# A float32 four-layer forward pass: the last steps of the third layer's input stage and the first of its out projection in another order

**Trace summary.** One profiled execution on the slowest core, in us unless ns is written; L12 is line 12 of the kernel. 1 busy time (PEld: TensorE's weight loads), 2 busy tenths in 40 slices (PEclk: granted clock), 3 DMA queues, 4 the chain that ended last, 5 costly groups with the idle time before them and its releaser, 6 DMA issues.

```text
span 989.0 us, 14227 instructions
## 1 busy us (share of the span) xinstructions
PE 958.2 (97%) x5636; PEld 807.0 (82%) x5636; DVE 637.6 (64%) x1142; ACT 559.4 (57%) x924; POOL 137.4 (14%) x170
## 2 busy tenths in 40 slices
PE   5998999999999999999999999999998999999997
PEld 4875788888888777688888888999977899988875
DVE  4767687774446465568775354865678567477883
ACT  5676565543434676655553343655686446277772
POOL 0657000000000000000000034343013001311100
PEclk9999999999999999999999999999999999999999
DMA  8722445555454424146455564234333643321201
GB/s 338 277 92 86 172 170 174 200 181 208 174 194 150 167 85 170 50 157 221 171 195 188 207 213 170 91 128 165 112 105 111 248 145 136 126 106 44 87 22 42
DMA packets 21922, 150.30 MB, mean 152 GB/s; under 512 B 2528, under 2 KB 2656, under 8 KB 4448
## 3 DMA queue, kind: packets, MB, share of 16 engines
q1 hardware_dynamic: 21856, 149.40, 42.7%
HBM read 148.35 MB, written 1.05 MB: 151 GB/s over the span
## 4 chain that ended last, share of the span: by engine, by line
PE 85%; ACT 6%; DVE 5%; POOL 2%; issue 1%; DMA 1%; SPq 0%; ACTq 0%; DVEq 0%
PE bank L191 18%; PE bank L193 17%; PE bank L192 17%; PE bank L1165 12%; PE bank L1166 6%; ACT w_hi L157 2%; DVE w_lo L161 1%; PE bank L931 1%; PE bank L2287 1%; PE bank L2311 1%; PE bank L2296 1%; PE bank L1606 1%; PE bank L763 1%; PE bank L955 1%; PE bank L944 1%
## 5 line engine op out<-in xcount | busy, mean ns | idle before, releaser
L161 DVE TENSOR_TENSOR w_lo<-raw,w_hi 128x2048 fp32r<-128x2048 f32 x122 | 281.1, 2306 | 143.5 <-ACT w_hi L157 143.4
L157 ACT ACTIVATE w_hi<-raw 128x2048 fp32r<-128x2048 f32 x136 | 259.5, 1911 | 111.7 <-PE bank L193 111.7
L1165 PE MATMUL bank<-h,w_hi 128*128 128x512 f32 x512 | 181.2, 396 | 0.0
L1166 PE MATMUL bank<-h,w_lo 128*128 128x256 f32 x512 | 144.4, 282 | 0.0
L191 PE MATMUL bank<-h,w_hi 128*128 128x256 f32 x448 | 129.6, 289 | 0.7 <-DVE nsa_kcv L2641 0.7
L192 PE MATMUL bank<-h,w_hi 128*128 128x256 f32 x448 | 125.2, 279 | 0.0
L193 PE MATMUL bank<-h,w_lo 128*128 128x256 f32 x448 | 125.0, 279 | 0.0
L1165 PEld LDWEIGHTS bank<-h,w_hi 128*128 128x128 f32 x512 | 96.2, 188 | 23.3 <-issue 0.2
L191 PE MATMUL bank<-w_hi,mlp_u_hi 128*128 128x512 f32 x256 | 100.6, 393 | 0.0
L193 PE MATMUL bank<-w_hi,mlp_u_lo 128*128 128x512 f32 x256 | 100.5, 393 | 0.0
L192 PE MATMUL bank<-w_lo,mlp_u_hi 128*128 128x512 f32 x256 | 99.7, 389 | 0.0
(11 more groups left out here) (391 smaller groups left out, 1659.0 us busy)
## 6 DMA issues: line engine op xcount, KB each, us to landing
raw<-in_chunks SPq DMA_DIRECT2D x136, 1024.0 KB, 4.8
xres<-in_x SPq DMA_DIRECT2D x2, 512.0 KB, 5.7
raw<-in_chunks SPq DMA_DIRECT2D x2, 512.0 KB, 7.4
out<-final_xn SPq DMA_DIRECT2D x2, 512.0 KB, 2.6
ml_z<-in_ml SPq DMA_DIRECT2D x1, 896.0 KB, 6.5
even_const<-in_even SPq DMA_DIRECT2D x1, 576.0 KB, 15.0
small<-in_small SPq DMA_DIRECT2D x1, 559.5 KB, 13.3
final_gain<-in_fnorm SPq DMA_DIRECT2D x1, 512.0 KB, 3.6
```

What stands on the lines that cost most here:

```text
L157: act.activation(w_hi[slot][:, :], raw[slot][:, :], ACT.Copy).then_inc(hi_ready, 1)
L161: dve.tensor_tensor(w_lo[slot][:, :], raw[slot][:, :], w_hi[slot][:, :].bitcast(F32), ALU.subtract).then_inc(lo_ready, 1)
L1165: pe.matmul(dst[:, :], w_hi[slot][:, cols], h[:, k, :, :], start=(k == 0), stop=False)
L1166: last = pe.matmul(dst[:, 0:S], w_lo[slot][:, cols], h[:, k, 0, :], start=False, stop=(k == KT - 1))
```

**Timings so far.**

- Time, median of 3 runs: 989.31 us (987.84 to 990.56)
- The profiled execution's own time: 990.94 us
- Its span: 989.0 us
- PE busy: 958.2 us, 97% of the span
- PEld busy: 807.0 us, 82%
- DVE busy: 637.6 us, 64%
- ACT busy: 559.4 us, 57%
- POOL busy: 137.4 us, 14%
- DMA: 150.30 MB, mean 152 GB/s

**Computes.**

```python
x_in, z = jnp.split(h @ w_in, 2, axis=-1)               # 1024 -> 2048 and 2048
x_conv = jax.nn.silu(conv(x_in) + conv_b)
q, k, v = ...                                           # small block products of x_conv and x_in
hh = mlstm_chunkwise(q, k, v, gates)                    # 4 heads of width 512
hn = (hh - mu) * rsqrt(var + eps) * ln_w                # per head
return ((hn + skip * x_conv) * jax.nn.silu(z)) @ w_out  # 2048 -> 1024
```

**Patch.** On PE, the transposes of (2,0) and (3,0) move from behind chunk 15 to behind the first batch of the out projection, and those of (2,1) and (3,1) from there to behind the second batch. On ACT, the high parts of (0,1) move ahead of the normalised values of heads 2 and 3. On DVE, the low parts of (0,1) and then `keep_z(7)` move ahead of the split of chunk `c0 + 18` (`rest_for(dve, c0 + 15)`); the low parts of (1,1) stay behind that split. Nothing is added or removed.

```diff
--- before.py
+++ after.py
@@ -1713,8 +1713,6 @@
             self.turn_y(pe, 0, 1)
             self.turn_y(pe, 1, 1)
             self.in_whole(pe, 15)
-            self.turn_y(pe, 2, 0)
-            self.turn_y(pe, 3, 0)
             pe.wait_ge(self.z_kept.sem, self.z_kept.at(self.N_X))
             pe.wait_ge(self.mixed.sem, self.mixed.at(self.after(1, 1)))
             for n in range(N_G * ML_HEADS):
@@ -1727,6 +1725,9 @@
                     last = wide_half(pe, c, t, bank[2 * g + t][:, :], self.y_hi, self.y_lo,
                                      range(hd * ML_HEAD_TILES, (hd + 1) * ML_HEAD_TILES), hd == 0, hd == ML_HEADS - 1)
                     if (n, t) == (0, 0):
+                        self.turn_y(pe, 2, 0)
+                        self.turn_y(pe, 3, 0)
+                    if (n, t) == (0, 1):
                         self.turn_y(pe, 2, 1)
                         self.turn_y(pe, 3, 1)
                     if hd == ML_HEADS - 1 and t == 0:
@@ -1842,9 +1843,9 @@
             self.silu_z(act, 6)
             self.root(act, 1)
             round_for(act, c0 + 15)
+            self.high(act, 0, 1)
             self.normal(act, 2)
             self.normal(act, 3)
-            self.high(act, 0, 1)
             self.high(act, 1, 1)
             self.silu_z(act, 7)
             for hd, part in self.TURNS[4:]:
@@ -2022,10 +2023,10 @@
             self.mix(dve, 0, 1)
             self.mix(dve, 1, 1)
             self.normals(dve, 1)
+            self.keep_low(dve, 0, 1)
+            self.keep_z(dve, 7)
             rest_for(dve, c0 + 15)
-            self.keep_low(dve, 0, 1)
             self.keep_low(dve, 1, 1)
-            self.keep_z(dve, 7)
             for hd, part in self.TURNS[4:]:
                 self.mix(dve, hd, part)
             for hd, part in self.TURNS[4:]:
```

**Forecast.** The prediction took TensorE (PE), busy for 97% of the span, as the bound. Its terms, 2.86 + 1.32 - 0.86 = 3.3 us (3.32), taken from a median of 989.31, gave 986.0, range 984.6 to 988.4.

**Effect.** The edit hardly moved the run time (-0.35%).

The kernel took 987.25 us (median of 7 runs, 984.93 to 988.49) against 990.29 us for the one before (7 runs, 986.52 to 991.58). The ratio is 0.9965, with a 95% interval of 0.9948 to 0.9981: 0.35% faster, or 3.5 us by the ratio and 3.0 by the medians. 986.0 was forecast, in a range of 984.6 to 988.4.

The account below looks back on a forecast made before the run.

Parts of the forecast that it names:

- Start 2.86 earlier: At PE's wait for `keep_z(7)`: with DVE's new order the out projection starts at 747.22 instead of 750.08, 2.86 us earlier.
- Clock 1.32 back: Projection's first batch: idle stretch shrinks from 3.27 to 1.47, PE's clock does not fall, 1.32 us won back.
- Transposes 0.86: Transposes (2,0) and (3,0) on PE: cost nothing ahead of the wait, 0.86 us in the stream behind the first batch.
- Margins: ACT's high parts of (0,1) in time by 0.46 us; sixth low part ready 0.7 before projection's chunk 3.
- C: Last layer or projection's chunk 3: gain given back through another engine's pace or new waits, 988.3 to 989.3; chance 0.14.
- D: Projection's chunk 3: head 2's low parts on DVE come too late, slower at 991.6, up to 992.5; chance 0.04.
- The whole: Whole kernel: gain of 3.32 us, taking the median from 989.31 to 986.0.
- Rival B: Projection's start: clock falls all the same, gain 2.0 (987.3), or 0.5 (988.8) with a whole batch at half speed; chance 0.18.

Follow-up runs that it names:

- e8: Kernel before with only `keep_z(7)` moved ahead of the split on DVE, low parts of (0,1) still behind it; 987.96 us, one run.
- e3: Changed kernel with ACT's high parts of (0,1) put back behind the normalised values of heads 2 and 3; 985.84 us, one run.
- e4: Kernel before with twelve thrown-away products on PE ahead of the wait for `keep_z(7)`; 989.59 us, ratio 0.9986 to before.
- e12: The kernel of e4 run a second time, twelve thrown-away products in the kernel before; 989.12 us, one run.
- e7: Kernel before with PE's list of e5, ACT's and DVE's orders left as before; 987.77 us, ratio 0.9969 to before.
- e1: Changed kernel with PE's order of before, so only ACT's and DVE's orders are new; 987.32 us, ratio 0.9967 to before.
- e2: Kernel before with only PE's new order, ACT's and DVE's as before; 991.77 us, ratio 1.0020 to before.
- e5: Changed kernel with PE's first batch split by tiles and `keep_z(7)` awaited only at the second batch; 986.48 us, ratio 0.9951 to before.
- after again: The changed kernel run once more without edits; 987.14 us, ratio 0.9967 to before.

**Why the prediction was right.**

- **Start 2.86 earlier.** From chunk 15's last product to the projection's first it was 4.61 before and is 1.73 now: 2.88. e8 and e3 show the three pieces, in S: z alone brings 0.56, ACT's part carries 0.57, the rest comes with the low parts of (0,1) ahead of the split.
- **Clock 1.32 back.** The first batch took 2.89 in place of 4.18, so 1.29. e4 and e12 gave 1.29 and 1.31 with nothing else changed. That it would not fall behind a gap of 1.47 was right in both profiles, and e7 (1.69) and e3 (2.03) kept 1.00 too, in one profile each. The reason given, that this gap lies among dense products, was not tested apart from its length.
- **Transposes 0.86.** The terms were right: 0.79 in the stream and the slower start. But the step's sentence that they "cost nothing before", read as a price list, says that they should have stayed, and e1 shows that this is wrong. The prediction looked for what is late next with the transposes moved, not with the transposes left. DVE's new order makes the mixes late for the old place, and the wait (0.85, with the starts 1.22) is larger than the price.
- **Margins.** 0.46 forecast for ACT's high parts and 0.49 found, 0.7 for the sixth low part and 0.7 found. No wait came up at chunk 3, and DVE's low parts took 4.24 for eight, as before (4.22). Rivals C and D have nothing in the trace.
- **The whole.** 3.32 was the sum, 3.29 is S, 3.0 and 3.5 the medians and the ratio. The time itself came out 1.25 above the 986.0, since that was counted from a median of three runs, 989.31. Seven runs put the kernel before at 990.29, and that less 3.3 is 987.0, beside 987.25 measured. The other ratios agree with S within their intervals: e1 3.3 by ratio against 2.92, e2 2.0 longer against 2.26, e7 3.1 against 3.07, e5 4.9 against 5.02. So what is won there is kept to the end, since PE is the bound of what follows.
- **Rival B** was given 0.18 for this gap. A fall was not seen in two profiles, which is no proof that it never comes: the same gap of 1.75 in the last layer was followed by 0.50 in the profile before and by 1.00 in the one after, as the last heading shows. That it stayed away in both may in part be luck.

**What to carry to other kernels.**

A wait names only its last releaser. Before an operation is moved because a wait names it, look up which of the others that the waiter needs comes next. Here z alone was worth 0.56 of 3.29. What one engine's list puts off (DVE's mixes behind a split) must be asked of the other engine's list as well: what speaks for moving the transposes is DVE's list, not PE's (0.37 in S). The shortest way was neither: ask which part of a wait the first instructions need, by bank and by tile, and split the first batch so that it asks for no more.

**What had not been expected.**

**The clock falls differently in executions of the same code, and far from the change.** Ahead of 343 us the program has two short gaps, the second in the earlier trace rows. PE in two stretches, before:

```profile
343.00:353.00 10.00, 10.00 (x48) 0.83 0.04 10
955.00:963.00 8.00, 6.99 (x36) 0.79 0.20 67
```

after:

```profile
343.00:353.00 10.00, 10.00 (x34) 0.67 0.04 7
955.00:963.00 8.00, 7.43 (x48) 1.00 0.21 67
```

and e1:

```profile
343.00:353.00 10.00, 10.00 (x55) 1.00 0.13 29
955.00:963.00 8.00, 7.42 (x43) 1.00 0.18 62
```

The code up to 343 is the same in all three, and the mean clock of the ten us behind is 0.83, 0.67 and 1.00. So PE loses 1.7, 3.3 and nothing of these ten us. The three executions came to chunk 15's last product at 745.47, 746.55 and 744.15, in the same order as their losses, though not by the same amounts: PE's waits in the first 11 us differ too. In the second stretch it is 0.79, 1.00 and 1.00, behind the same gap of 1.75. (In after and e1 that gap ends earlier, at 953.78 and 951.76, and the clock is 1.00 from there to 955 as well.) Together these are as large as the whole effect of the change. One profile's span against another's (989.0 and 985.8) thus shows 3.2 for the change by chance: 3.29 at the change, 1.08 lost ahead of it, and some 1.0 won at the fall behind it that did not come.

**The spread of single runs goes with the clock.** Each run has a mean granted clock over its whole span, to 0.001, which is 1 us of 989. Of the 30 runs of the kernel before that stand beside e1, twelve had 0.994 and took 991.4 on average, seven had 0.996 and took 989.6, two had 0.999 and took 986.7. From 0.994 to 0.999 that is 4.7 us, and 0.005 x 989 = 4.9. So most of the spread is time at half speed. At the same clock of 0.996 five runs of after again took 987.7, or 1.9 less than before: what S leaves of the change without its clock term is 3.29 - 1.29 = 2.0. It agrees with the split of the sum, and not by S alone.

**A longer gap came with a longer fall.** In e2 the gap was 1.06 longer than before (4.33 against 3.27), which is the time that the transposes had filled. The clock was at 0.50 for all of the first batch, where before it came back to 1.00 within it, and this cost 1.40 more in the profile. The mean clock of its twelve runs was 0.9940, against 0.9952 for the 30 of before, which is 1.2 us, so it was not this one execution alone. That the length of the gap sets the length of the fall is not shown: behind the same gap at 343 us one execution lost 1.7 and another 3.3.
